# Neighbourhood attention in a one-core hybrid block: query tiles of 16 columns x 8 rows with 256 near keys each

### What does this kernel compute?

```python
SEQ, CTX_LEN, GRID_W = 512, 256, 64
NA_HEADS, NA_HEAD_DIM, NA_WIN_R, NA_WIN_C = 8, 64, 8, 16

def _na_latent(q, k, v, k_ctx, v_ctx, rpb):
    b, s, h, d = q.shape
    rows = s // GRID_W
    kr = min(NA_WIN_R, rows)
    row_start = np.clip(np.arange(rows) - kr // 2, 0, rows - kr)
    row_idx = row_start[:, None] + np.arange(kr)
    col = np.arange(GRID_W)
    col_start = np.clip(col - NA_WIN_C // 2, 0, GRID_W - NA_WIN_C)
    col_ok = (col[None, :] >= col_start[:, None]) & (col[None, :] < col_start[:, None] + NA_WIN_C)
    ...
    bias = jnp.where(col_ok[None, None, :, None, :], bias, NEG_INF)
    scale = d ** -0.5
    ...
    s_win = jnp.einsum('brqhd,brjkhd->bhrqjk', qg, kg).astype(jnp.float32) * scale + bias[None]
    s_ctx = jnp.einsum('brqhd,bchd->bhrqc', qg, k_ctx).astype(jnp.float32) * scale
    ...
    p = jax.nn.softmax(scores, axis=-1).astype(q.dtype)
    ...
    o = jnp.einsum('bhrqjk,brjkhd->brqhd', p_win, vg) + jnp.einsum('bhrqc,bchd->brqhd', p_ctx, v_ctx)
    return o.reshape(b, s, h * d)
```

### What does the change do?

A query tile becomes 16 columns by 8 rows. Such a tile needs at most 32 columns of keys, 256 in all, and the 256 context keys: 512 columns of scores a step where there were 768. Queries and keys are put into column order while they leave PSUM (tile 0 of the keys holds the 8 leftmost and the 8 rightmost columns; tile t the 16 columns from 16t - 8). The values leave their projection with tokens on partitions, so they are written to DRAM and read back in column order. The bias has three variants of 256 columns a head (left edge, middle, right edge), copied under a mask by five instructions a head where there was one; it is cleared once for all heads, and read by eight transfers a head into two buffers. A step has four transposes into one bank, one copy out of it, and four value blocks. Lines without a sign are left out of the diff.

```diff
--- before.py
+++ after.py
@@ -143,7 +143,7 @@
-        namask = at("namask", [P, GRID], 2, I32)
+        namask = at("namask", [P, 80], 182, I32)
@@ -270,6 +270,13 @@
+        def columns(a, t):
+            if t == 0:
+                return a.rearrange("p (r s c) -> p s r c", s=8, c=8)[:, 0:8:7]
+            return a.rearrange("p (r c) -> p r c", c=GRID)[:, :, 16 * t - 8:16 * t + 8]
@@ -312,7 +319,8 @@
-        rpb_rep = dram("rpb_rep", [NA_H, GRID, RPB_T])
+        NREP = 24
+        rpb_rep = dram("rpb_rep", [NA_H, NREP, RPB_T])
@@ -326,12 +334,15 @@
-        prob = at("prob", [P, 3, TOK], 164)
-        probT = at("probT", [P, 2, TOK], 173)
-        braw = at("braw", [P, 14, GRID], 179)
-        bias = at("bias", [P, 2, 14, GRID], 182.5)
+        prob = at("prob", [P, 3, 512], 164)
+        probT = at("probT", [P, 2, 512], 173)
+        braw = at("braw", [P, 2, GRID // 8, 32], 179)
+        bias = at("bias", [P, 2, 3, 256], 183)
-        bias_in, bias_done, scores, scores_read, smax = (esem(n) for n in ("bias_in", "bias", "scores", "scores_read", "smax"))
+        v_dram = dram("v_dram", [SEQ, 512])
+        v_out, v_in = esem("v_out"), esem("v_in")
+        bias_in = [esem(f"bias_in{i}") for i in range(2)]
+        bias_done, scores, scores_read, smax = (esem(n) for n in ("bias", "scores", "scores_read", "smax"))
@@ -361,23 +372,33 @@
+        def by_columns(name, tile, to):
+            bank, to = PS[:, tile["bank"], :], to[:, tile["t"]]
+            if tile["kind"] == "featc":
+                return [(to[:, SEQ:], bank[:, 0:CTX])]
+            if name == ("q_na",):
+                return [(to[:, 0:SEQ].rearrange("p (t r c) -> p t r c", t=4, c=16), bank.rearrange("p (r t c) -> p t r c", t=4, c=16))]
+            inner = bank.rearrange("p (r c) -> p r c", c=GRID)[:, :, 8:56].rearrange("p r (t c) -> p t r c", c=16)
+            return [(to[:, P:SEQ].rearrange("p (t r c) -> p t r c", t=3, c=16), inner),
+                    (to[:, 0:P].rearrange("p (s r c) -> p s r c", s=2, c=8), columns(bank, 0))]
-                ctx_part = tile["kind"] == "featc"
-                cols = slice(SEQ, TOK) if ctx_part else slice(0, SEQ)
-                act.activation(hi[:, tile["t"], cols], PS[:, tile["bank"], 0:CTX] if ctx_part else PS[:, tile["bank"], :], ACT.Copy)\
-                   .then_inc(qk_hi, 1)
+                for o, src in by_columns(name, tile, hi):
+                    ins = act.activation(o, src, ACT.Copy)
+                ins.then_inc(qk_hi, 1)
-                ctx_part = tile["kind"] == "featc"
-                cols = slice(SEQ, TOK) if ctx_part else slice(0, SEQ)
-                dve.tensor_tensor(lo[:, tile["t"], cols], PS[:, tile["bank"], 0:CTX] if ctx_part else PS[:, tile["bank"], :],
-                                  hi[:, tile["t"], cols].bitcast(F), ALU.subtract).then_inc(emptied["D"], 1)
+                for (o, src), (h, _) in zip(by_columns(name, tile, lo), by_columns(name, tile, hi)):
+                    ins = dve.tensor_tensor(o, src, h.bitcast(F), ALU.subtract)
+                ins.then_inc(emptied["D"], 1)
@@ -408,14 +429,24 @@
-                    if h:
-                        sp.wait_ge(bias_done, h)
-                    off = h * GRID * RPB_T + WIN_C - 1
-                    for half in range(2):
-                        sp.dma_start(braw[64 * half:64 * half + 64],
-                                     bass.AP(tensor=rpb_rep.tensor, offset=off + (1 - half) * RPB_C,
-                                             ap=[[RPB_T - 1, GRID], [RPB_C, 14], [1, GRID]])).then_inc(bias_in, 16)
+                    if h >= 2:
+                        sp.wait_ge(bias_done, 4 * (h - 1))
+                    off = h * NREP * RPB_T + (WIN_R - 1) * RPB_C + WIN_C // 2 - 1
+                    for r in range(WIN_R):
+                        sp.dma_start(braw[16 * r:16 * r + 16, h % 2],
+                                     bass.AP(tensor=rpb_rep.tensor, offset=off + r * (RPB_T - RPB_C),
+                                             ap=[[RPB_T - 1, 16], [RPB_C, 8], [1, 32]])).then_inc(bias_in[h % 2], 16)
+                        load_to(sp, LAST2)
+                        wait_tiles(sp, ("v_na",))
+                        sp.dma_start(v_dram.rearrange("(t p) d -> p t d", p=P), vna[:, 0:TT, :]).then_inc(v_out, 16)
+                        sp.wait_ge(v_out, 16)
+                        by_cell = v_dram.rearrange("(r c) d -> r c d", c=GRID)
+                        for s in range(2):
+                            sp.dma_start(vna[64 * s:64 * s + 64, 0, :], by_cell[:, 56 * s:56 * s + 8, :]).then_inc(v_in, 16)
+                        for t in range(1, TT):
+                            sp.dma_start(vna[:, t, :], by_cell[:, 16 * t - 8:16 * t + 8, :]).then_inc(v_in, 16)
@@ -424,16 +455,13 @@
-                pool.dma_start(rpb_rep, bass.AP(tensor=na_rpb.tensor, offset=0, ap=[[RPB_T, NA_H], [0, GRID], [1, RPB_T]]))\
+                pool.dma_start(rpb_rep, bass.AP(tensor=na_rpb.tensor, offset=0, ap=[[RPB_T, NA_H], [0, NREP], [1, RPB_T]]))\
-                for h in range(NA_H):
-                    if h >= 2:
-                        pool.wait_ge(smax, (h - 1) * TT)
-                    pool.memset(bias[:, h % 2], NEG).then_inc(bias_clear, 1)
+                pool.memset(bias[:, :, :, :], NEG).then_inc(bias_clear, 1)
@@ -471,7 +499,7 @@
-                    act.activation(prob[:, i % 3, SEQ:], PS[:, 2 + 5 * (i % 2), 0:CTX], ACT.Copy, scale=NA_D ** -0.5).then_inc(ctx_read, 1)
+                    act.activation(prob[:, i % 3, 256:], PS[:, 2 + 5 * (i % 2), 0:CTX], ACT.Copy, scale=NA_D ** -0.5).then_inc(ctx_read, 1)
@@ -486,8 +514,7 @@
-                        act.activation(probT[:, j % 2, 0:512], PS[:, 3, :], ACT.Copy).then_inc(pT_a, 1)
-                        act.activation(probT[:, j % 2, 512:], PS[:, 4, 0:CTX], ACT.Copy).then_inc(pT_a, 1)
+                        act.activation(probT[:, j % 2], PS[:, 3 + j % 2, :], ACT.Copy).then_inc(pT_a, 1)
@@ -547,19 +574,29 @@
-                            dve.wait_ge(bias_in, 32 * (h + 1))
-                            dve.wait_ge(bias_clear, h + 1)
-                            dve.copy_predicated(bias[:, h % 2], namask[:, None, :].to_broadcast([P, 14, GRID]), braw[:, :, :])\
-                               .then_inc(bias_done, 1)
-                            dve.wait_ge(bias_done, h + 1)
+                            dve.wait_ge(bias_in[h % 2], 16 * WIN_R * (h // 2 + 1))
+                            dve.wait_ge(bias_clear, 1)
+                            table = braw[:, h % 2]
+                            for v, tile, first, n, m in ((1, None, 0, 32, 0), (0, 0, 8, 8, 32), (0, 1, 16, 16, 40), (2, 1, 0, 16, 56), (2, 0, 16, 8, 72)):
+                                if tile is None:
+                                    o = bias[:, h % 2, v].rearrange("p (t r c) -> p t r c", t=2, c=16)
+                                    w = namask[:, m:m + n].rearrange("p (t c) -> p t c", t=2)[:, :, None, :].to_broadcast([P, 2, 8, 16])
+                                    t_in = table.rearrange("p r (t c) -> p t r c", t=2)
+                                else:
+                                    at0 = 64 if (v, tile) == (2, 0) else P * tile
+                                    o = bias[:, h % 2, v, at0:at0 + 8 * n].rearrange("p (r c) -> p r c", c=n)
+                                    w = namask[:, None, m:m + n].to_broadcast([P, 8, n])
+                                    t_in = table[:, :, first:first + n]
+                                if v == 1:
+                                    dve.copy_predicated(o, w, t_in)
+                                else:
+                                    dve.copy_predicated(o, w, t_in).then_inc(bias_done, 1)
+                            dve.wait_ge(bias_done, 4 * (h + 1))
-                        dve.scalar_tensor_tensor(out=prob[:, i % 3, 0:512].rearrange("p (j k) -> p j k", k=GRID),
-                                                 in0=PS[:, i % 2, :].rearrange("p (j k) -> p j k", k=GRID),
-                                                 scalar=NA_D ** -0.5,
-                                                 in1=bias[:, h % 2, 6 - 2 * qt:14 - 2 * qt, :],
-                                                 op0=ALU.mult, op1=ALU.add).then_inc(scores_read, 1)
+                        dve.scalar_tensor_tensor(out=prob[:, i % 3, 0:256], in0=PS[:, i % 2, 0:256], scalar=NA_D ** -0.5,
+                                                 in1=bias[:, h % 2, (qt + 1) // 2], op0=ALU.mult, op1=ALU.add).then_inc(scores_read, 1)
@@ -574,7 +611,8 @@
-                        dve.tensor_copy(onaT[rows, h // 2, qt * P:(qt + 1) * P], PS[0:64, 5 + j % 2, 0:P]).then_inc(ona_done, 1)
+                        dve.tensor_copy(onaT[rows, h // 2].rearrange("p (r c) -> p r c", c=GRID)[:, :, 16 * qt:16 * qt + 16],
+                                        PS[0:64, 5 + j % 2, 0:P].rearrange("p (r c) -> p r c", c=16)).then_inc(ona_done, 1)
@@ -613,6 +651,10 @@
+                def near(k, qt):
```

(31 more changed lines are left out.)

### Where does the old version spend its time?

One profiled execution on the slowest core, in us unless ns is written; L12 is line 12 of the kernel. 1 busy time (PEld: TensorE's weight loads), 2 busy tenths in 40 slices (PEclk: granted clock), 3 DMA queues, 4 the chain that ended last, 5 costly groups with the idle time before them and its releaser, 6 DMA issues. The chain is left out here.

```text
span 1857.5 us, 29901 instructions
## 1 busy us (share of the span) xinstructions
PE 1627.7 (88%) x7654; PEld 1302.1 (70%) x7655; DVE 1012.4 (54%) x1228; ACT 814.4 (44%) x1076; POOL 346.3 (19%) x316
## 2 busy tenths in 40 slices
PE   4898999977888988999876879999999998999844
PEld 1787888863566867888665768877877877788631
DVE  2526861223664252332336676687676678667637
ACT  3415651134443222222213146677666677666500
POOL 1000000000000000000001024454434435445220
PEclk8897999987889989999987889999999999999977
DMA  9221111213223212322251368798888899778447
GB/s 343 85 68 30 31 44 63 68 52 136 98 90 117 91 46 93 111 91 91 68 192 54 114 216 281 244 336 280 289 303 279 284 337 326 275 260 304 159 193 292
DMA packets 119319, 317.29 MB, mean 171 GB/s; under 512 B 39590, under 2 KB 41902, under 8 KB 110544
## 3 DMA queue, kind: packets, MB, share of 16 engines
q1 hardware_dynamic: 99024, 281.00, 44.0%
q0 software_dynamic: 20224, 35.37, 5.4%
HBM read 312.09 MB, written 42.91 MB: 191 GB/s over the span
## 5 line engine op out<-in xcount | busy, mean ns | idle before, releaser
L1753 DVE TENSOR_TENSOR mlo<-wraw,mhi 128x2048 fp32r<-128x2048 f32 x156 | 355.7, 2289 | 139.9 <-ACT mhi L1689 139.3
L1689 ACT ACTIVATE mhi<-wraw 128x2048 fp32r<-128x2048 f32 x156 | 298.3, 1920 | 118.0 <-issue 68.9
L226 DVE TENSOR_TENSOR wlo<-raw,whi 128x2048 fp32r<-128x2048 f32 x51 | 116.6, 2291 | 307.9 <-ACT whi L218 307.9
L218 ACT ACTIVATE whi<-raw 128x2048 fp32r<-128x2048 f32 x51 | 97.5, 1913 | 368.8 <-PE PS L233 367.0
L231 PE MATMUL PS<-mhi,xT_hi 128*128 x544 | 219.9, 404 | 0.0
L233 PE MATMUL PS<-mlo,xT_hi 128*128 x544 | 213.7, 393 | 0.0
L232 PE MATMUL PS<-mhi,xT_lo 128*128 x544 | 212.5, 391 | 0.0
L1670 POOL DMA_INDIRECT y_dram<-ysb,slotcur x68 | 124.2, 1826 | 323.7 <-ACT ysb L1726 317.1
L231 PE MATMUL PS<-hT_hi,whi 128*128 128x512 f32 x416 | 164.7, 396 | 14.0 <-PEq L1024 6.1
L232 PE MATMUL PS<-hT_hi,wlo 128*128 128x512 f32 x416 | 163.8, 394 | 0.0
L233 PE MATMUL PS<-hT_lo,whi 128*128 128x512 f32 x416 | 163.8, 394 | 0.0
(11 more groups left out here) (357 smaller groups left out, 2960.8 us busy)
## 6 DMA issues: line engine op xcount, KB each, us to landing
wraw<-in_w_exp_gate_dram SPq DMA_DIRECT2D x104, 512.0 KB, 4.5
wraw<-in_w_exp_up_dram SPq DMA_DIRECT2D x104, 512.0 KB, 5.9
wraw<-in_w_exp_down_dram SPq DMA_DIRECT2D x52, 1024.0 KB, 6.4
raw<-in_w_in_dram SPq DMA_DIRECT2D x36, 1024.0 KB, 4.9
wmr<-in_w_mod_dram SPq DMA_DIRECT2D x32, 512.0 KB, 4.2
yb<-y_dram SPq DMA_DIRECT2D x8, 2048.0 KB, 12.7
wm<-in_w_mod_dram SPq DMA_DIRECT2D x8, 1024.0 KB, 14.1
raw<-in_w_branch_gla_dram SPq DMA_DIRECT2D x4, 1024.0 KB, 5.0
```

Source lines behind the costliest of these rows:

```text
L218: act.activation(whi[:, i % NSPLIT], raw[:, i % NRAW], ACT.Copy).then_inc(hi_done, 1)
L226: dve.tensor_tensor(wlo[:, i % NSPLIT], raw[:, i % NRAW], whi[:, i % NSPLIT].bitcast(F), ALU.subtract)\
L1689: act.activation(mhi[:, s, :], wraw[:, s], ACT.Copy).then_inc(mhi_done[pc], 1)
L1753: dve.tensor_tensor(mlo[:, s, :], wraw[:, s, :], mhi[:, s, :].bitcast(F), ALU.subtract).then_inc(mlo_done[pc], 1)
```

### What were the times without the change?

| | |
|---|---|
| median of 3 runs | 1862.89 us (1857.79 to 1870.3) |
| the profiled execution's own time | 1859.36 us |
| its span | 1857.5 us |
| busy over the span | PE 88%, PEld 70%, DVE 54%, ACT 44%, POOL 19% |
| first latent value tile copied / last | 110.68 us / 121.56 us |
| last projection of the stage, its DVE part starts | 143.95 us |
| bias addition of step 0 starts | 149.14 us |
| maximum of the last step starts | 261.3 us |
| first matmul of the next mixer | 269.72 us |

### Faster or slower?

Run time went up by 5.9%.

| | before | after |
|---|---|---|
| median | 1861.18 us (4 runs) | 1971.62 us (4 runs, 1968.26 to 1973.79) |
| ratio | | 1.0593, 95% interval 1.0571 to 1.0616 |
| span of the profiled execution | 1857.5 us | 1967.8 us |
| first maximum to last maximum of the attention loop | 111.4 us | 80.4 us (145.1 to 225.5) |
| first matmul of the next mixer | 269.72 us | 231.78 us |

Attention gained more than was forecast: in these two traces the next mixer starts 37.9 us earlier, the experts' stage 40.7 us. The experts' stage, of which the change touches no line, then takes 149.0 us more, and the rest behind it 2.0 us more: -40.7 + 149.0 + 2.0 = +110.3 us, the difference of the spans.

A forecast was written before the change was run, and what follows sets the result against it. The prediction took TensorE to bound the attention loop. Savings of 19 us at full clock, about 5 in six early steps and 1.5 in the drain, less under 1 for split key copies, gave about -25 us: 1838 us, range 1828 to 1857.

The forecast's parts named there:

- TensorE bounds the attention loop: Attention loop: TensorE sets the 3.49 us step without gaps; after the change its own work falls to 2.5 us a step.
- VectorE close behind and the two in each other's way: Attention loop after the change: VectorE needs 2.6 us a step, both engines hinder each other, so a step takes 2.75 us.
- the steps at full clock: Attention loop: twenty-five steps at full clock fall from 3.5 to 2.75 us each, saving 19 us.
- the six early ones: First six steps of the attention loop, slower at a low clock: they save about 5 us.
- The transfers of the values through DRAM, and the small ones of the bias, are hidden: Ahead of and in attention: values needed some 30 us after their last tile is copied, bias transfers a head ahead; no cost.
- The way to the other side: Attention loop: TensorE gets the low clock, steps take about 4.7 us, some 35 us more, 1898 us; slower by over 1%: 0.10.
- its drain: The drain behind the attention loop was to save 1.5 us.

### Why was the prediction wrong?

The forecast was 1838 us, from 1828 to 1857; 1971.62 us were measured, where the kernel before took 1861.18 us.

**The main cause.** The change lengthened the program of SyncE, the engine that issues the transfers, by 55 instructions. This moved its loop over the experts, 307 instructions long, from instruction 934 of its program to 989, a place from which the loop has to fetch instructions again and again. The trace counts 183 packets of 8 KB on the instruction queue where it counted 31. Meanwhile SyncE issues no weight loads: in one hole of 9.04 us between two issues three such packets start, and no wait is recorded there. As a result ScalarE waits 210.0 us for the down weights (48.1 before), and the experts' stage takes 814.8 us for 665.8. That is +149.0 us, more than the gain of attention. That the place of the loop is the cause is shown by runs that only added fulfilled waits to SyncE's program. The kernel before with 55 such instructions, so that its loop starts at 989 as well, took 2008.34 us with 183 fetches. The kernel after with 16 or 64 took 1825.52 and 1825.16 us with 31 and 32. With 13 instead of 16 it took 1999.05 us. The kernel before with 311, a start 256 beyond 989, took 2005.39 us. The queue does not name the engine whose instructions it carries; that they are those of SyncE's loop follows from these edits, which touch SyncE's program alone, and from the holes in its timeline.

The Trainium skill, page "Runtime: NRT & Kernel Launch", section "Instruction fetch mechanics", says that an engine holds two blocks of 256 instructions and that a taken branch outside them must first fetch its target. These runs fit it in the period: 989 and 1245, 256 apart, are both slow. They fit it in the width too, though they only bound it: a loop of 307 that must lie in two blocks has some 307 - 256 = 51 bad starts in every 256 (45 for the 301 instructions left after assembly), and the runs put the width between 14 (989 and 1002 are slow) and 50 (954 and 1005 are fast). The traces show packets of 8 KB on the queue, 152 more of them for 149 us, about 1 us of loss for each on average.

**The step that failed.** The prediction's sum ended with the attention stage; everything behind it was put at no change, and the experts' stage there took 149.0 us more. It judged the added transfers by whether their data come in time and whether weight loads queue behind them. That they also lengthen an instruction stream with a long loop further on was in no term, in no rival, and not in the range. The profile before could have told how little room SyncE had: 45.0 us of waiting between 1150 and 1750 us, 16 waits of at most 7.9 us each. It did not show that the loop stood near a bad place.

**TensorE bounds the attention loop: right.** This was the forecast's basis for the gain of attention. Steps at full clock fell from 3.49 to 2.51 us, and the estimate for TensorE alone had been 2.5. The parts were estimated at 0.85 for scores, 0.6 for transposes and 1.05 for values; they are 0.91, 0.59 and 1.01.

**VectorE close behind and the two in each other's way: wrong.** The forecast put VectorE at 2.6 us a step and, as two engines so close would hinder each other, the step at 2.75. The five masked copies of a head cost 1.2 us, as the one large copy before did, not the estimated 1.9: the 256-column copy takes 437 ns and the four small ones in a row 0.76 us together. VectorE's instructions came to 2.03 us a step (424, 686, 153, 487 and 280 ns) and 0.3 for the masked copies, 2.3 us in all, and TensorE ran without gaps. So a step saved 0.98 us and not 0.74, and the loop took 31.0 us less from first to last maximum (80.4 for 111.4), not the 19 us of the steps at full clock and 5 of the six early ones.

**The transfers of the values through DRAM, and the small ones of the bias, are hidden: right.** The write was issued at 117.85 us, the reads from 122.06 to 125.17 us, and the first value matmul of the loop starts at 151.98 us. They did postpone one weight load, for which ScalarE waited 15.5 us ahead of the loop; yet the first bias addition starts 38.4 us after the first value tile is copied (144.61 after 106.20), as in the kernel before (149.14 after 110.68).

**The way to the other side, TensorE no longer saturated and granted a low clock in the loop, some 35 us more: did not occur.** With 41.86 of 42.00 us busy from 183.5 to 225.5 us, TensorE was granted the full 2.4 GHz there. Its clock did fall in the experts' stage, from 0.95 to 1.00 by stretch before (1200 to 1700 us) to 0.86 to 0.90, where it was busy 78.25 us in 100 on average for 94.87 before. This goes with the late weights: over the whole execution the clock was 0.905 in the kernel after and 0.935 in the same kernel with 64 instructions added.

**What the attention change is worth by itself.** With 64 fulfilled waits' instructions added, so that SyncE's loop is at a good place, the changed kernel took 1825.16 us against 1858.55, ratio 0.982 (0.9786 to 0.9854). That is 33.4 us, where 25 were forecast. In these two traces about 3 us arise ahead of the attention loop (the first value tile is copied at 107.64 us for 110.68 us; the forecast had nothing there, and the cause was not looked for). The loop itself takes 28.8 us less (82.6 for 111.4), and its drain some 2.

Left open: which of the SyncE loop's many short branches cause the fetches, where exactly the bad stretch of starts begins and ends, and why the loss of one bad start differs from that of another (the experts' splits took 840.5 us at 1002 and 814.8 at 989). This was not tried.

### What carries over to other kernels?

When a stage that no line of a change touches becomes slower, look first at the instruction queues of the profile and at whether the issuing engine still waits for anything: here 31 against 183 fetches and 45.0 us of waits against none pointed to the cause. A change that adds instructions to an engine moves every later loop of that engine, and the loop of 307 instructions here had starts from which it ran much slower. So compare both kernels at a few positions (some fulfilled waits ahead are enough) before a verdict on the change. Whether a shorter loop on the DMA-issuing engine would be free of this was not tried. The verdict on this change turns on it: +5.9% at one place and -1.8% at another.

### What did the runs show of the hardware that was not expected?

- A loop of 307 instructions on SyncE ran with 31 or 32 packets on the instruction queue in the whole execution from the starts 934, 954, 1005 and 1053, and with 152 to 154 more packets of 8 KB, and 146 to 174 us more against the same kernel at a good start, from 989, 1002 and 1245.
- Three instructions moved the same kernel from 1999.05 to 1825.52 us.
- Small copies under a mask are cheap in a row: two of 64 and two of 128 columns took 0.76 us together, 384 columns in all, where the one of 896 columns took 1196 ns.
